# New order tables for four engines' instruction streams, with three added waits, in a decoder layer on eight cores

## The edit

TensorE, ScalarE, VectorE and GpSimd get a new order table (that of the queue engine SP stays): the same steps, in another interleaving. Within a stream the steps keep their order. Three waits are added, for buffers that share memory with others: ScalarE's feed-forward 2 waits until the merge has left the gate buffers, ScalarE's squares of norm 2 wait until the merge's second products have been made, and one VectorE product of feed-forward 2 waits for the adds of norm 2.

```diff
 ORDER_PE = """
-a9 f5 a7 f10 a4 f7 a4 f2 a4 f7 a4 f247 b f2 b f5 b f4 b f6 b f b f4 p2 b p2 b p4 s2 v2 q v4 p v2 p v s2 v s2 q s p2 s
-v2 q s2 q s2 q v s2 v s q s p q2 v2 q2 p q s2 v2 s2 p v2 s3 p s q v2 p s2 v2 s2 p v s q2 s2 p s p v q2 p2 s2 q p2 s2
...
-u q5 u q2 u2 q3 u2 q5 u2 A2 u2 q2 u q u2 q u q3 u2 q9 u q4 u3 q2 u2 q7 u q u3 q A3 q A q A u q u2 q3 u q2 u q u2 q2 u
-q2 u q u3 q5 u3 q u q4 u3 A3 u A3 u2 A3 u2 A7 u4 A11 u A5 u A u2 A25 u2 B96 w21 c w c w24 c w2 c w4 g4 w4 c2 w6 g4 c
-w2 g3 c g240 d2 g5 d g3 d g12 d2 g3 d g3 d5 g3 d6
+a10 f2 a3 f a2 f2 a f10 a f a3 f6 a4 f3 a3 f6 a f a2 f a f a f244 b f b f7 b f2 b f7 b2 f5 p2 b2 p6 v2 s2 v2 q v2 p
+v2 p s v2 q s4 p2 s v2 q2 s2 q s2 v2 s3 q p s q2 v2 q s p s q v s v q s2 p s2 v2 s p v2 q p s2 p v s q2 p s4 p v s q
...
+u2 q2 u q u q2 u q u q u q2 u q3 u q2 u3 A q4 u q u q2 u2 q3 A u q u q2 u2 q A q6 u3 q4 u2 q4 u q4 A q3 u A u2 q3 A q
+u2 q3 u q u q u A u q2 u q2 u2 q2 u2 q4 u2 A2 u q u q3 u2 q2 u q u q2 u q A u A u A2 u A2 u A u2 A u A3 u A3 u A u2
+A29 u3 A6 u A7 B u B2 u B87 w3 B2 w2 B2 w2 B2 w16 c w c w12 c w5 c w g w g2 w2 g w3 g2 w c w c w3 g w g w g w9 g2 c g
+c g236 d g3 d g6 d g2 d g7 d g3 d g3 d g2 d2 g3 d g3 d8
 """
 ORDER_ACT = """
-a12 f3 a4 f a4 f2 a2 f a2 f21 02 f60 b38 p4 b2 p7 v2 p3 v p4 v3 s q s2 v3 q p3 v s q v2 s2 q v2 q v p4 v2 s p s p2 s
...
-q t2 q2 t2 q t q t6 u q u q u2 q2 A q u2 q3 u2 q4 u4 A u2 q2 A u2 q u2 q2 u q u2 q u q3 u q u q4 u2 q2 u q u3 q t q
-t3 q u3 t4 q3 A u5 q2 u A q u t3 q2 u2 q t4 q2 t u2 q2 u2 q2 u2 q3 u4 q2 u2 q u2 q u2 q2 u2 q u2 q u2 q2 u q2 u q u2
-q u2 q t4 q u2 q u2 t4 u2 q2 u2 t2 u2 q t q t q t2 q3 t q u q u2 q u t q3 u2 q A q A u2 A q2 u2 q u2 q u q u q u2 q
-u2 q u2 q u2 q u2 q2 u A u2 A u3 A u2 A t3 A t u2 A5 u4 A u A u A7 t5 B2 t7 B30 c28 g2 c8 g2 c2 g c g2 c g81 d50
+a12 f3 a4 f a3 f2 a5 f32 0 f12 0 f38 b38 p4 b2 p7 v2 p2 v p4 v3 s p s q s v2 p q v p v s q v2 s p s q v3 q p2 v p2 s
...
+q3 u2 q u2 q u t u2 t q u A t2 q2 A u2 t q t q u A u2 t q2 u t2 A q u q u t q A t3 u q u t2 u q u t q2 u q u q A q u2
+q3 u4 q u2 q2 A u q u2 q u q2 u2 q u q u3 q2 u q u q u2 q u A u t q u q t u2 t u t2 q u q t2 u q u t u q A u q2 u q t
+u q t q t u2 t2 q t2 q u q t q4 u q u2 q u q3 u3 q u2 q u q2 u2 q u q u3 q2 u3 q u q A q u3 q2 u q u2 t q u2 t2 q2 u
+t q u2 q u2 t u t2 q2 A u q t u t q t q t u q2 t3 u q t q3 u t q u q u2 A q2 u2 q2 u2 q u q u2 q u2 q2 u5 q u q A u q
+u q u q A u2 A u3 A u3 A t3 A u A2 u A t u A2 u A4 t A u A2 t u A u2 A t5 B t B t4 B28 c2 B c3 B c19 g c3 g c5 g2 c6
+g2 c2 g82 d50
 """
 ORDER_DVE = """
-02 a2 x8 a2 x8 f a f2 a f a x6 a x2 f3 x8 f147 p f2 p2 f8 y2 f y3 f4 y3 f4 y3 f3 y5 f4 y f y2 f2 y f y s y3 p4 y p y7
...
+a 0 a2 x5 a x5 f x2 0 f x a x3 a f2 a x7 a x f2 x3 f x5 f147 p f9 y2 f y f y f6 y4 f y f y2 f3 p f y f y f y2 f p y5
...
@@ -701,6 +707,8 @@
                 yield
 
         def ffn(f):
+            if f:
+                act.wait_ge(s["mBm"], 32)
             for n in range(88):
                 act.wait_ge(s["gate%d" % f], n + 1)
                 if n >= 2:
@@ -880,6 +888,8 @@
                 for c in range(8):
                     n = 8 * tt + c
                     act.wait_ge(s["resw"], n + 1)
+                    if n == 0:
+                        act.wait_ge(s["mBb"], 32)
                     if n >= 4:
                         act.wait_ge(s["add2"], 3 * (n // 4 - 1) + (1, 3, 2, 3)[n % 4])
                     h.activation(out=sqy[n % 4][:], in_=hTs[1][:, tt, c, :], func=AF.Square).then_inc(s["sq2"], 1)
@@ -988,6 +998,8 @@
                 gi = group_of(j)
                 dve.wait_ge(s["silu%d" % f], n + 1)
                 dve.wait_ge(s["up%d" % f], n + 1)
+                if f and j == 6:
+                    dve.wait_ge(s["add2"], 24)
                 if gi:
                     dve.wait_ge(s["down%d" % f], 32 * (gi - 1) + 28 + tt + 1)
                 h.tensor_tensor(out=actT[f][:, j - FFN_GROUPS[gi][0], tsl(tt)], in0=sg[f][n % 2][:], in1=banks[2 + n % 2][:],
```

More of the change, by code:

```diff
@@ L30 @@
 ORDER_PE = """
-a9 f5 a7 f10 a4 f7 a4 f2 a4 f7 a4 f247 b f2 b f5 b f4 b f6 b f b f4 p2 b p2 b p4 s2 v2 q v4 p v2 p v s2 v s2 q s p2 s
-v2 q s2 q s2 q v s2 v s q s p q2 v2 q2 p q s2 v2 s2 p v2 s3 p s q v2 p s2 v2 s2 p v s q2 s2 p s p v q2 p2 s2 q p2 s2
-q v2 s q s2 q s v q2 v q p2 q v2 u s2 q2 s2 p2 q s3 u2 s q3 p2 s2 v2 s2 p v s2 v s u q s q u p u v q s p s p v s2 p2
-s3 u2 s v q v p2 s2 v p2 v q2 u s2 v2 p2 s2 u q p v2 q p s u q2 u p2 s q p q p q2 s2 q v2 s2 q s3 q2 p2 u q p u s q p
-s2 q v2 s2 v2 s3 q u s p u p s2 p2 s3 v2 s2 q s q u2 p2 s v2 s p2 s v2 s4 u2 s v2 s2 q2 s2 p2 s2 q p2 s v s q u2 v s2
@@ L36 @@
-q2 s2 q2 v2 s2 q2 s u2 q s q u2 q2 s2 q2 u s2 q2 s3 u2 q s q u q3 u q u2 q u q2 u A u3 A2 q2 u A6 u A q u2 A2 q A2 q
-u q14 u2 A4 q u3 q3 u2 q3 u2 q3 u2 q6 u2 q6 u q2 u A2 u3 A2 u A q3 u2 q3 u2 q3 u2 q u q7 u q3 u2 q2 u q7 u q3 u2 q3
-u2 q2 u q A3 u3 A q10 A u3 A u A q3 A u3 q5 u3 q6 u q3 u q u3 q u q4 u3 q4 u q3 u3 q2 u q3 u3 q2 u q3 u3 q u q4 u2 q
-u q5 u q2 u2 q3 u2 q5 u2 A2 u2 q2 u q u2 q u q3 u2 q9 u q4 u3 q2 u2 q7 u q u3 q A3 q A q A u q u2 q3 u q2 u q u2 q2 u
-q2 u q u3 q5 u3 q u q4 u3 A3 u A3 u2 A3 u2 A7 u4 A11 u A5 u A u2 A25 u2 B96 w21 c w c w24 c w2 c w4 g4 w4 c2 w6 g4 c
@@ L41 @@
-w2 g3 c g240 d2 g5 d g3 d g12 d2 g3 d g3 d5 g3 d6
+a10 f2 a3 f a2 f2 a f10 a f a3 f6 a4 f3 a3 f6 a f a2 f a f a f244 b f b f7 b f2 b f7 b2 f5 p2 b2 p6 v2 s2 v2 q v2 p
+v2 p s v2 q s4 p2 s v2 q2 s2 q s2 v2 s3 q p s q2 v2 q s p s q v s v q s2 p s2 v2 s p v2 q p s2 p v s q2 p s4 p v s q
+v2 q p s2 p q2 s2 v2 q p s q s2 p v q s v q p s2 q2 s p q2 u s4 v2 u s q2 p2 u q p s q s p v s p v s2 p s2 u q u s v
+q v p2 s2 q u v s p v q s u s2 p s v2 s p2 v2 q u s q p2 v2 s p2 s q s p v s v s q p s q2 p2 q2 u s p q u q p s q s v
@@ new lines @@
+s q s v s q s2 q u p2 u2 q2 s p2 q s2 q v s u v s4 v s v u p2 s2 v u s v p s2 p s2 v s q v q u p s u s p q s v2 s2 p
+s2 p s q u2 v2 s2 p2 s q s p s3 p s q v2 q s2 q u2 s q2 s v q2 u2 s3 q2 s u2 q2 v s2 q2 s u s q s3 q s u2 q4 u q6 u q
+u q u2 q A2 q u2 A q A2 q A q3 u q A u A q2 u2 q A q A2 u2 A q5 A2 q u3 A q2 u q u A2 q2 u q3 u q3 u2 q u2 q u A q A
+q u q u q4 u q2 u A q u q u q u2 q5 u q u q u q2 u q A2 u2 q2 u2 q4 u q2 u A u q2 u q3 u2 A q u2 q3 u q A u2 q3 u A
+q2 u2 q A u2 q5 u q2 u q A u q3 u2 q3 u q u q11 u3 A q2 u q2 u q3 u q u q u q2 u q2 u2 q2 u q u q3 u q u2 q u q A q
@@ L45 @@
-q v p4 s q s2 p3 v q v2 p4 q v3 s q s2 p2 q v3 p q v3 p2 q p u p s3 q p3 q u2 p v p3 v s3 p3 q u3 p4 v s2 p3 q s p4
-u2 v3 q p3 v3 p4 v2 q p3 s q p4 q s2 v q v2 q p3 s q p4 s2 v q u2 v p3 s u s2 p4 q v u2 s3 p3 v u2 q u p4 v3 s3 v2 p3
-u2 q v p3 s p s2 q v3 q p3 q v u v u q s v s q u s q u2 q u q s3 q u2 q u4 t q2 u2 t2 u2 A q u A2 t u3 q u A u A q t
-q t2 q2 t2 q t q t6 u q u q u2 q2 A q u2 q3 u2 q4 u4 A u2 q2 A u2 q u2 q2 u q u2 q u q3 u q u q4 u2 q2 u q u3 q t q
-t3 q u3 t4 q3 A u5 q2 u A q u t3 q2 u2 q t4 q2 t u2 q2 u2 q2 u2 q3 u4 q2 u2 q u2 q u2 q2 u2 q u2 q u2 q2 u q2 u q u2
@@ L50 @@
-q u2 q t4 q u2 q u2 t4 u2 q2 u2 t2 u2 q t q t q t2 q3 t q u q u2 q u t q3 u2 q A q A u2 A q2 u2 q u2 q u q u q u2 q
-u2 q u2 q u2 q u2 q2 u A u2 A u3 A u2 A t3 A t u2 A5 u4 A u A u A7 t5 B2 t7 B30 c28 g2 c8 g2 c2 g c g2 c g81 d50
+a12 f3 a4 f a3 f2 a5 f32 0 f12 0 f38 b38 p4 b2 p7 v2 p2 v p4 v3 s p s q s v2 p q v p v s q v2 s p s q v3 q p2 v p2 s
+v s p3 s v q p4 q s p s p s p v2 q v p4 q v3 q p2 s p s2 q v3 q p4 s q u2 s p s q p2 v2 u v q p4 v s u s p3 s v q p4
+u v u p q p s p s2 p4 v3 q p3 v3 p4 v q p3 s v q p3 q p s2 v q u q u p2 v p q s v p4 s2 q v q u2 v p s p s2 p v u p4
@@ new lines @@
+u v s2 p2 s p u2 q p4 v2 s v s u s p3 u v2 q p v p2 s p s2 q u v p v u q v q p u2 q p s u q s2 q v u v u q u s q s2 v
+q3 u2 q u2 q u t u2 t q u A t2 q2 A u2 t q t q u A u2 t q2 u t2 A q u q u t q A t3 u q u t2 u q u t q2 u q u q A q u2
+q3 u4 q u2 q2 A u q u2 q u q2 u2 q u q u3 q2 u q u q u2 q u A u t q u q t u2 t u t2 q u q t2 u q u t u q A u q2 u q t
+u q t q t u2 t2 q t2 q u q t q4 u q u2 q u q3 u3 q u2 q u q2 u2 q u q u3 q2 u3 q u q A q u3 q2 u q u2 t q u2 t2 q2 u
+t q u2 q u2 t u t2 q2 A u q t u t q t q t u q2 t3 u q t q3 u t q u q u2 A q2 u2 q2 u2 q u q u2 q u2 q2 u5 q u q A u q
@@ L52 @@
+u q u q A u2 A u3 A u3 A t3 A u A2 u A t u A2 u A4 t A u A2 t u A u2 A t5 B t B t4 B28 c2 B c3 B c19 g c3 g c5 g2 c6
+g2 c2 g82 d50
 """
 ORDER_DVE = """
-02 a2 x8 a2 x8 f a f2 a f a x6 a x2 f3 x8 f147 p f2 p2 f8 y2 f y3 f4 y3 f4 y3 f3 y5 f4 y f y2 f2 y f y s y3 p4 y p y7
-p s3 p4 v s3 v s p2 s5 v s2 p2 s2 p o v s2 o v s7 p5 s5 v s4 p5 s3 v s2 p2 s p2 s3 v s2 p v s3 u s u s3 p u p3 s p s
-v u s3 u s4 p4 u2 s p s u2 s7 p4 u p v s5 u2 p4 v u p s3 v s u p4 u p u p s2 v s3 p2 s4 p2 u2 p s2 v s3 p2 s4 p u2 p
@@ new lines @@
+f4 y4 p4 y2 p y6 s p3 s2 p2 s v s4 o v p2 s p s4 v s2 p s2 p o v s3 v s6 p5 s9 p4 v p s4 v s2 p2 s2 v p s p2 s9 v u2
+p3 u p s2 p u2 s v s6 p u p3 u p u s5 u s p s p s p2 s u p v s p3 v p s p s3 u v s4 p4 u p u p s3 v s2 p s2 p s2 p u
```

(10 more changed lines are left out.)

## The program it belongs to

```python
h = x + 0.5 * swiglu(rmsnorm(x), ffn1)            # 1024 -> 2 * 2816 -> 1024
u = rmsnorm(h)
hg_q, hg_f, hg_i, hg_og, att, gate_hg, gate_att = split(u @ w_in)      # 8704 columns
# branch A: gated recurrence, 4 heads, state 128x128, in chunks
f = lb + (1 - lb) * sigmoid(hg_f);  k = 1 - f
S_t = diag(f_t) S_{t-1} + k_t i_t^T;  o_t = S_t^T q_t
y_hg = rmsnorm_per_head(o) * gain * silu(hg_og)
# branch B: causal dilated window attention with ALiBi, 3 groups of 8 heads,
# (window, dilation) = (128,1), (512,4), (2048,16); the groups are summed by their
# softmax denominators
y_att = sum_g(o_g * softmax_over_groups(log_denominator_g))
h = h + (sigmoid(gate_hg) * (y_hg @ w_A) + sigmoid(gate_att) * (y_att @ w_B)) @ w_out
h = h + 0.5 * swiglu(rmsnorm(h), ffn2)
out = rmsnorm(h) * gain
```

## The kernel as it stood

| | us |
|---|---|
| median of 3 runs | 1682.45 (1682.43 to 1683.06) |
| the profiled execution, its own time | 1682.53 |
| its span on the slowest core | 1681.0 |
| TensorE (PE) busy | 1624.1 |
| VectorE (DVE) busy | 752.5 |
| ScalarE (ACT) busy | 596.6 |
| GpSimd (POOL) busy | 226.4 |

### Profiler output for the unedited kernel

One profiled execution on the slowest core, in us unless ns is written; L12 is line 12 of the kernel. 1 busy time (PEld: TensorE's weight loads), 2 busy tenths in 40 slices (PEclk: granted clock), 3 DMA queues, 4 the chain that ended last, 5 costly groups with the idle time before them and its releaser, 6 DMA issues.

```text
span 1681.0 us, 26531 instructions; the slowest of 8 cores (1677.8 to 1681.0 us)
## 1 busy us (share of the span) xinstructions
PE 1624.1 (97%) x9318; PEld 798.4 (47%) x9318; DVE 752.5 (45%) x1227; ACT 596.6 (35%) x1016; POOL 226.4 (13%) x321
## 2 busy tenths in 40 slices
PE   5999999999989999899999999999999999999997
PEld 2444444444434545456566664344444444444444
DVE  4414213312475575764456565454631421331237
ACT  3310110011345666666575754423431011001133
POOL 3100100010341221210000000102420010001023
PEclk9999999999989999999999999999999999999999
DMA  8430141291052000022222213553034032105105
GB/s 242 61 59 13 28 79 26 39 150 25 1 164 75 14 14 14 8 45 48 38 37 45 36 27 48 103 155 88 1 49 71 13 54 49 30 1 88 26 0 201
DMA packets 29600, 95.22 MB, mean 57 GB/s; under 512 B 3232, under 2 KB 5408, under 8 KB 26912
## 3 DMA queue, kind: packets, MB, share of 16 engines
q0 software_dynamic: 23472, 65.19, 22.9%
q1 hardware_dynamic: 6000, 28.34, 4.7%
HBM read 133.52 MB, written 16.78 MB: 89 GB/s over the span
## 4 chain that ended last, share of the span: by engine, by line
PE 92%; ACT 3%; DVE 2%; issue 2%; DMA 1%; POOL 1%; DVEq 0%; ACTq 0%; POOLq 0%
PE bank L360 18%; PE bank L348 18%; PE bank L387 18%; PE bank L511 9%; PE bank L525 5%; PE bank L410 4%; PE bank L596 3%; PE bank L642 3%; PE bank L617 3%; PE bank L580 2%; PE bank L439 2%; PE bank L628 2%; PE bank L604 2%; PE bank L561 1%; DMA s_hT<-xT 1%
## 5 line engine op out<-in xcount | busy, mean ns | idle before, releaser
L348 PE MATMUL bank<-s_xnT,s_wgu 128*128 128x512 bf16 x1408 | 334.2, 380 | 0.2 <-DMA s_wgu<-wgu 0.2
L360 PE MATMUL bank<-s_xnT,s_wgu 128*128 128x512 bf16 x1408 | 332.6, 379 | 0.1
L993 DVE TENSOR_TENSOR s_actT<-s_sg,bank 128x512 bf16<-128x512 f32 x176 | 120.7, 688 | 452.2 <-PE bank L360 443.6
L708 ACT ACTIVATE s_sg<-bank 128x512 f32<-128x512 f32 x176 | 104.8, 597 | 603.9 <-PE bank L348 603.8
L387 PE MATMUL bank<-s_actT,s_wd 128*128 128x512 bf16 (+1 forms) x1472 | 307.1, 370 | 0.3 <-DVE s_hT L1015 0.2
L387 PEld LDWEIGHTS bank<-s_actT,s_wd 128*128 128x128 bf16 x1472 | 143.8, 98 | 161.2 <-issue 1.2
L348 PEld LDWEIGHTS bank<-s_xnT,s_wgu 128*128 128x128 bf16 x1408 | 137.9, 98 | 166.9 <-issue 1.5
L360 PEld LDWEIGHTS bank<-s_xnT,s_wgu 128*128 128x128 bf16 x1408 | 137.7, 98 | 166.4 <-issue 0.6
L1015 DVE SCALAR_TENSOR_TENSOR s_hT<-bank,s_hT 128x512 f32<-128x512 f32 (+1 forms) x200 | 132.8, 670 | 141.7 <-PE bank L387 141.6
L511 PE MATMUL bank<-s_xnT,s_watt 128*128 128x512 bf16 x768 | 181.5, 379 | 2.1 <-ACT s_qR L817 1.2
L1147 DVE TENSOR_TENSOR s_tmp<-bank,s_bias 128x512 f32<-128x512 f32 (+1 forms) x200 | 101.1, 550 | 58.0 <-PE bank L561 47.2
(11 more groups left out here) (142 smaller groups left out, 1412.0 us busy)
## 6 DMA issues: line engine op xcount, KB each, us to landing
s_wgu<-wgu POOLq DMA_DIRECT2D x44, 512.0 KB, 6.4
s_wd<-wd POOLq DMA_DIRECT2D x44, 256.0 KB, 11.7
s_watt<-watt POOLq DMA_DIRECT2D x36, 256.0 KB, 3.6
hsp<-s_hT SPq DMA_DIRECT2D x4, 2048.0 KB, 9.8
s_hT<-hsp SPq DMA_DIRECT2D x4, 2048.0 KB, 10.4
s_hT<-xT POOLq DMA_DIRECT2D x6, 1024.0 KB, 22.0
outT<-s_hT SPq DMA_DIRECT2D x6, 1024.0 KB, 3.9
s_whg<-whg POOLq DMA_DIRECT2D x8, 512.0 KB, 14.2
```

The source lines that it names most:

```text
L348: i = h.matmul(banks[gb][:], lhsT=w[:, kc * 128:(kc + 1) * 128], rhs=xnT[:, kc, tsl(tt)], start=kc == 0, stop=kc == 7)
L360: i = h.matmul(banks[ub][:], lhsT=w[:, (8 + kc) * 128:(9 + kc) * 128], rhs=xnT[:, kc, tsl(tt)], start=kc == 0, stop=kc == 7)
L708: h.activation(out=sg[f][n % 2][:], in_=banks[n % 2][:], func=AF.Silu).then_inc(s["silu%d" % f], 1)
L993: h.tensor_tensor(out=actT[f][:, j - FFN_GROUPS[gi][0], tsl(tt)], in0=sg[f][n % 2][:], in1=banks[2 + n % 2][:], op=ALU.mult).then_inc(s["h ...
```

## Timing with the edit

Faster: a run takes 1.5% less time than it did.

| | before | after |
|---|---|---|
| time, us | 1682.4 | 1657.9 |
| ratio, 95% interval | | 0.9853 (0.9834 to 0.9872) |
| span of the profiled execution, us | 1681.0 | 1656.3 |
| TensorE busy, us | 1624.1 | 1615.4 |
| ScalarE busy, us | 596.6 | 607.2 |

The kernel is 24.6 us faster, outside the forecast range. Times here are those of undisturbed executions; some of both kernels, with one die at a lower clock, lay far above 1682 us.

The account below looks back on a forecast made before the run. TensorE was taken to bound the kernel, so only its gaps give time: 12 us of 23.8, plus 1 us at the opening, less 4 us for table loads, 9 us faster: 1673.5 us, range 1662 to 1687 us.

Parts of the forecast that it names:

- The gaps: TensorE's idle time where the recurrence runs (21.1 us) and at the second merge (2.7 us): about half closes, 12 us.
- the sum: Whole kernel: 12 us from TensorE's gaps plus 1 us at the opening, less 4 us of stalls: 9 us faster.
- The table loads: ScalarE, Ln and tanh alternating: 16 more loads, 20.5 us of ScalarE, mostly hidden; 4 us of new TensorE stalls charged.
- the prediction's other side: ScalarE's added loads hold up evictions TensorE needs, 16 us; gaps close only 6 us: about 1692 us; slower, chance 0.21.
- The opening: Kernel start: 15.2 us wait, mostly the first transfer and the norm's chain; 1 us expected from it.

## Review

### Why the prediction was wrong in size

**The main cause.** The time came from the stretch in which the recurrence runs among attention projections: it took 243.5 us before and 221.2 after. With the new tables in that stretch alone the kernel took 1665.9 us instead of 1682.4; with all other parts of the change and not that one, 1678.0. What does it is the order of recurrence and attention steps together: the recurrence's new order on all four engines without the attention's new places took 1704.8, and the attention's new places without the recurrence's new order 1726.4. Moving steps in TensorE's table alone gave nothing either: 20 steps later took 1693.0, and the recurrence's steps earlier at 12 places 1686.3. Whether all four engines need their new table is not shown.

**Direction, and where.** The prediction said that TensorE bounds the kernel, that only its gaps can give time, and that they lie where the recurrence runs. That was right.

**The gaps.** It expected about half of 23.8 us of idle time (21.1 us in three stretches between 490 and 700 us, and 2.7 us at the second merge half) to close, 12 us. By the same reading 14 closed: 21.1 us became 8.9, and 2.7 became 0.8. The step that failed is the price of a closed gap, taken as its idle time between two fixed times: the sum had 10.55 us for the stretch (half of 21.1), and it gave 20.6. The recurrence went on to 730 us, behind the last of the three stretches, and a stop of TensorE costs more than its idle time.

Measured as the stretch's length less its matmuls at 215.8 ns for 512 columns, the stretch had lost 39.1 us and then lost 18.5: 20.6 us, of which idle time is 13.9 (23.1 to 9.2). Of the other 6.7 us, 4.4 lie at the stops, which went from 50 to 24: TensorE lost 31.5 us there before, with 23.1 us of idle time, and 13.2 after, with 9.2. The last matmul ahead of a stop takes 0.38 us by the trace where one in an unbroken run takes 0.216, and idle time counts only from its end. The rest, 2.3 us, is mostly the clock: where the recurrence begins, 10.2 us at 1.2 GHz instead of 2.4 became 3.4. The prediction quoted the granted clock of 0.83 there and put no price on it. That price is in part chance, since three of the eight cores before had a spell of only 3.4 us too; the slowest core, which sets the time, had 10.2.

**The table loads.** It counted 16 more loads of ScalarE's function table and charged 4 us for them. There were 12 more. The part from the end of the recurrence to the second merge half, where most of them lie, lost 11.6 us before and 11.4 after, so no net cost shows; and with the new tables behind the stretch alone, which bring the same 12 loads, the kernel took 1678.0 us and not the 1681 or more that was forecast for such a cost. What the 12 loads cost by themselves was not separated from what the new order gained around them. Loads are not free everywhere: with 14 further loads put among the tanh steps, and nothing moved, the kernel was 13 us slower. The mechanism of the prediction's other side (a held-up ScalarE step on which TensorE waits) is real; the new order has 11 of its 12 more loads ahead of 1000 us, where TensorE stands 0.6 us in 300.

**The opening.** It expected 1 us from it; on the slowest core the first recurrence projection came 1.4 us later instead, with the wait for ScalarE's first squares at 15.3 us against 15.2 and that for VectorE's at 2.5 against 1.1.

**What it left out.** The end behind the last up projection of feed-forward 2 gave 2.0 us, and the second merge half with the output projection 3.5, where the sum held half of 2.7: there, too, 3.4 us at 1.2 GHz behind the wait went with it.

The forecast of 9 us becomes the measured time by these steps: 10 us more from the stretch (20.6 instead of half of 21.1), 4 from the loads, 2 from merge and output projection, 2 from the end, less 2.4 at the opening: about 25.

What stays open is which single pairs of steps on which engines close the gaps: neither half of the order gains anything by itself, and none was separated further.

### What to carry to other kernels

Treat the order tables of engines that wait for each other as one object: here 20 steps moved later in TensorE's table alone closed the waits aimed at and opened larger ones, and half of a good order was slower than the old one, by 22 and 44 us where both halves gave 17. Price a stage by its length less its back-to-back work on the bounding engine, not by idle time between fixed times; here that is 39 us lost against 21 us of idle time. Whether a table load costs is read from the wait of the engine that needs the next result of ScalarE, not from ScalarE's busy share.

### What the runs showed of the hardware that was not expected

In these traces a switch between the two function tables takes the load and nothing beside it. ScalarE's timeline in the run with more loads (start, us, line, operation):

```profile
1008.19 1.28 ACT L874 ACT_TABLE_LOAD   x1
1009.49 0.60 ACT L874 ACTIVATE s_sA<-bank 128x512 f32<-128x512 f32 x1
1010.10 1.28 ACT L876 ACT_TABLE_LOAD   x1
1011.39 0.20 ACT L876 ACTIVATE s_lbd<-s_oml 128x1 f32<-128x1 f32 x1
```

The load starts 0.01 us after the tanh has ended, and the next function 0.01 to 0.02 us after the load. The Trainium skill, "ScalarE: Activation LUTs", section "What ACT_TABLE_LOAD costs", gives the same 1283 ns for the load and about 1380 ns for a drain beside it, 2.66 us in all; no such drain is seen here, and the measurement decides.
